# A two-layer hybrid step on one core: the start of the MLP with its second activation sum per tile and a program of its own for the first pair

### Which function is being tuned?

```python
def rmsnorm(x, g):
    r = lax.rsqrt(jnp.mean(x * x, axis=-1, keepdims=True) + NORM_EPS)
    return x * r * g

def layer(x, ...):
    h = rmsnorm(x, g1)
    z = h @ w_in                       # 1024 -> 2824 columns
    ...                                # sliding-window attention, chunkwise mLSTM
    mix = concat([attn, hm], axis=-1)
    x = x + mix @ w_out
    u = rmsnorm(x, g2) @ w_up          # 1024 -> 4096
    x = x + square(relu(u)) @ w_down   # 4096 -> 1024
    return x, ...
```

### What was edited?

The second activation sum is made for each of its four tiles straight from x and the gain, as soon as that x tile is there, with its sign turned (the rounding turns it back). The full-width scaled copies `xn` come after the split copies. For the first pair the two sets of weight sums trade places: `s21`'s values go to the buffers that `s34` uses, and the other way round. ScalarE and VectorE run a program of their own for the first pair, `first_pair`, in which the third and fourth activation sums, their rounding, the first pair's remaining weights and the second pair's weights have a fixed order. The squares of x go to the second to fourth pairs, three, three and two of them, ahead of the fourth `snap` copy. TensorE's products keep their order and number; only what they wait for and which buffers they read in the first pair changes.

```diff
                 t = HALF if n % 2 and k < 4 else T
                 A(xh[:, k, 0:t], x[:, k, 0:t], ACT.Copy, scale=gain(n, k)).then_inc(s_xh, 1)
-                if n % 2:
-                    A(xn[k // 4][:, k % 4, :], x[:, k, :], ACT.Copy, scale=gain(n, k)).then_inc(s_xn, 1)
-
-            def round_sums(l, n, b, lo, hi):
-
-                act.wait_ge(s_tf, 5 * l + n)
-                src = t2f if b == 1 else tf[:, b]
-                A(th[:, b, lo:hi, :], src[:, lo:hi, :], ACT.Copy).then_inc(s_th, 1)
+
+            def whole_tile(n, k):
+                A(xn[k // 4][:, k % 4, :], x[:, k, :], ACT.Copy, scale=gain(n, k)).then_inc(s_xn, 1)
+
+            def round_sums(l, n, b, lo=0, hi=4):
+
+                act.wait_ge(s_tf, 7 * l + n)
+                if b == 1:
+                    A(th[:, b, lo:hi, :], t2f[:, lo:hi, :], ACT.Copy, scale=-1.0).then_inc(s_th, 1)
+                else:
+                    A(th[:, b, lo:hi, :], tf[:, b, lo:hi, :], ACT.Copy).then_inc(s_th, 1)
 
             def rms_of(n):
 
@@ -732,8 +735,8 @@
                     act.wait_ge(*up_loaded(l, g, pi))
...
-                    act.wait_ge(s_su, 4 * u + 3)
+                def up_hi_s21(u, n=3):
+                    act.wait_ge(s_su, 4 * u + n)
                     A(w_tile(w_hi, slot_m + 1), s21[:].rearrange("p a k c -> p (a k) c"), ACT.Copy).then_inc(s_uh, 1)
 
                 def up_hi_s34(u):
@@ -769,16 +772,48 @@
...
 
+                def first_pair():
+
+                    u = UP * l
+                    bank_a, bank = psum[:, 6, 0:HALF], psum[:, bank_c, 0:HALF]
+                    act.wait_ge(s_pr, 7 * u + 1)
+                    act.wait_ge(s_fd, u + 2)
+                    A(snap[:, 0, :], bank_a, ACT.Copy).then_inc(s_snap, 1)
+                    whole_tile(2 * l + 1, 7)
+                    up_hi_s21(u, 4)
+                    act.wait_ge(s_pr, 7 * u + 3)
+                    act.wait_ge(s_fc, u + 2)
+                    A(snap[:, 1, :], bank_a, ACT.Copy).then_inc(s_snap, 1)
+                    round_sums(l, 6, 2)
+                    act.wait_ge(s_pr, 7 * u + 4)
+                    act.wait_ge(s_c22, u + 1)
+                    A(snap[:, 2, :], bank, ACT.Copy).then_inc(s_snap, 1)
+                    up_hi_a22(0)
+                    up_hi_raw(0, 1)
+                    round_sums(l, 7, 3)
+                    act.wait_ge(s_pr, 7 * u + 5)
+                    A(snap[:, 3, :], bank_a, ACT.Copy).then_inc(s_snap, 1)
+                    act.wait_ge(s_pr, 7 * u + 6)
+                    up_hi_s21(u + 1)
+                    up_hi_s34(u + 1)
+                    even_tile(u, 0)
+
+                def squares(k):
+
+                    if k >= 3:
+                        act.wait_ge(s_sa, 6 * l + k - 2)
+                    A((ssum, rms, sqr)[0 if k == 0 else 1 + k % 2][:], x[:, k, :], ACT.Square).then_inc(s_sq, 1)
+
                 def group(g, first=False, last=False):
-                    for pi in range(4):
+                    if first:
+                        first_pair()
+                    for pi in range(int(first), 4):
                         u = UP * l + 4 * g + pi
                         bank_a = psum[:, 6 + pi % 2, 0:HALF]
 
                         act.wait_ge(s_pr, 7 * u + 1)
...
-                        if first and pi == 0:
-                            round_sums(l, 4, 2, 0, 4)
                         up_hi_a22(pi)
                         if pi:
                             odd_tile(u - 1, pi - 1)
...
                         A(snap[:, 2, :], psum[:, bank_c + pi % 2, 0:HALF], ACT.Copy).then_inc(s_snap, 1)
-                        if first and pi == 0:
-                            round_sums(l, 5, 3, 0, 4)
                         if pi < 3:
                             up_hi_s21(u + 1)
                         else:
                             down_hi(g, 1)
+                        if first:
+                            for k in range(3 * pi - 3, min(3 * pi, KT)):
+                                squares(k)
 
                         act.wait_ge(s_pr, 7 * u + 5)
...
                         even_tile(u, pi)
-                        if first:
-                            for k in (2 * pi, 2 * pi + 1):
-                                if k >= 3:
-                                    act.wait_ge(s_sa, 6 * l + k - 2)
-                                A((ssum, rms, sqr)[0 if k == 0 else 1 + k % 2][:], x[:, k, :], ACT.Square).then_inc(s_sq, 1)
                     odd_tile(UP * l + 4 * g + 3, 3)
...
                 n = 2 * l + 1
                 split(g0 + S_WOM + 2)
-                norm_tile(n, 0)
-                norm_tile(n, 1)
-                split(g0 + S_WOM + 3)
-                norm_tile(n, 2)
-                norm_tile(n, 3)
+                for k in range(4):
+                    norm_tile(n, k)
+                    whole_tile(n, k)
+                    if k == 1:
+                        split(g0 + S_WOM + 3)
                 up_hi_s34(UP * l)
-                round_sums(l, 1, 0, 0, 4)
+                round_sums(l, 1, 0)
                 act.wait_ge(s_tile, end_tile(slot_m - 2))
                 up_hi_raw(0, 0)
                 norm_tile(n, 4)
                 norm_tile(n, 5)
+                round_sums(l, 3, 1, 0, 2)
+                whole_tile(n, 4)
+                whole_tile(n, 5)
                 norm_tile(n, 6)
-                round_sums(l, 2, 1, 0, 3)
+                whole_tile(n, 6)
+                norm_tile(n, 7)
+                round_sums(l, 5, 1, 2, 4)
                 act.wait_ge(s_tile, end_tile(slot_m - 1))
-                up_hi_s21(UP * l)
-                norm_tile(n, 7)
-                round_sums(l, 3, 1, 3, 4)
 
                 group(0, first=True)
                 with act.Fori(1, GROUPS - 1) as g:
...
-                def up_sums(g, pi, v):
...
-                    V.tensor_tensor(s21[:, 1], a21, a22, ALU.add).then_inc(s_su, 1)
-                    V.tensor_tensor(s34[:, :, 0:P], a11, a21, ALU.add).then_inc(s_su, 1)
+                    s1, s2, s3, s4 = s21[:, 1], s21[:, 0], s34[:, :, 0:P], s34[:, :, P:2 * P]
+                    if swapped:
+                        s1, s2, s3, s4 = s4, s3, s2, s1
+                    V.tensor_tensor(s1, a21, a22, ALU.add).then_inc(s_su, 1)
+                    V.tensor_tensor(s3, a11, a21, ALU.add).then_inc(s_su, 1)
                     dve.wait_ge(s_su, 4 * u + 1)
-                    V.tensor_tensor(s21[:, 0], s21[:, 1], a11, ALU.add).then_inc(s_su, 1)
+                    V.tensor_tensor(s2, s1, a11, ALU.add).then_inc(s_su, 1)
                     dve.wait_ge(s_su, 4 * u + 3)
-                    V.tensor_tensor(s34[:, :, P:2 * P], s21[:, 0], a12, ALU.add).then_inc(s_su, 1)
+                    V.tensor_tensor(s4, s2, a12, ALU.add).then_inc(s_su, 1)
...
+                def add_square(k):
+                    dve.wait_ge(s_sq, KT * l + k + 1)
+                    if k > 1:
+                        dve.wait_ge(s_sa, 6 * l + k - 1)
+                    V.tensor_tensor(ssum[:], ssum[:], (rms, sqr)[k % 2][:], ALU.add).then_inc(s_sum if k == KT - 1 else s_sa, 1)
+
+                def sum_rounded(b, n, lo=0, hi=4):
+                    dve.wait_ge(s_th, 5 * l + n)
+                    if b == 1:
+                        V.scalar_tensor_tensor(tl[:, b, lo:hi, :], t2f[:, lo:hi, :], -1.0, f(th[:, b, lo:hi, :]),
+                                               ALU.mult, ALU.subtract).then_inc(s_tl, 1)
+                    else:
+                        V.tensor_tensor(tl[:, b, lo:hi, :], tf[:, b, lo:hi, :], f(th[:, b, lo:hi, :]), ALU.subtract).then_inc(s_tl, 1)
+
+                def first_pair():
+
+                    u = UP * l
+                    sum_rounded(0, 1)
+                    dve.wait_ge(s_xn, KT * (l + 1))
+                    V.tensor_tensor(tf[:, 2], xn[1][:, :, HALF:T], xn[0][:, :, HALF:T], ALU.subtract).then_inc(s_tf, 1)
+                    up_lo_s21(u, 3)
+                    sum_rounded(2, 4)
+                    V.tensor_tensor(tf[:, 3], t2f, xn[1][:, :, 0:HALF], ALU.subtract).then_inc(s_tf, 1)
+                    up_lo_a22(u, 0)
+                    up_lo_raw(u + 1, 1)
+                    sum_rounded(3, 5)
+                    dve.wait_ge(s_pr, 7 * u + 2)
+                    dve.wait_ge(s_snap, 4 * u + 1)
+                    dve.wait_ge(s_tl, 5 * (l + 1))
+                    dve.wait_ge(s_tf, 7 * (l + 1))
+                    V.tensor_tensor(mix[:, 0, 0:HALF], psum[:, bank_d, 0:HALF], snap[:, 0, :], ALU.add).then_inc(s_fd, 1)
+                    up_sums(0, 1, u + 1)
+                    dve.wait_ge(s_snap, 4 * u + 4)
+                    V.tensor_tensor(mix[:, 1, HALF:T], snap[:, 3, :], snap[:, 2, :], ALU.add).then_inc(s_c22, 1)
+                    dve.wait_ge(s_pr, 7 * u + 6)
+                    V.tensor_tensor(mix[:, 0, HALF:T], psum[:, bank_c, 0:HALF], snap[:, 1, :], ALU.add).then_inc(s_fc, 1)
+                    up_lo_s21(u + 1)
+                    up_lo_s34(u + 1)
+
```

(97 more changed lines are left out.)

### What did one profiled run look like?

How to read it: one execution, slowest core, us unless ns; L and a number is a source line. 1 busy time by engine, 2 the same in 40 slices (tenths; PEclk the granted TensorE clock), 3 DMA queues, 4 the chain that set the end, 5 groups by cost and what they waited for, 6 DMA issues and landing times.

```text
span 1400.3 us, 24715 instructions
## 1 busy us (share of the span) xinstructions
PE 1335.6 (95%) x10047; PEld 1294.8 (92%) x10047; DVE 920.8 (66%) x1446; ACT 617.7 (44%) x1050; POOL 80.2 (6%) x67
## 2 busy tenths in 40 slices
PE   5999999988899999999999999999789999999997
PEld 5999898888899999999999989889789999999997
DVE  5666787778548467476666777767764755845833
ACT  4334334357517327246242333344571561642832
POOL 2000001100000000000510000110000000000033
PEclk8999999999999999999999999999899999999998
DMA  6321221012122223223152121202131322221311
GB/s 193 91 66 61 68 57 59 22 55 91 61 91 91 91 65 119 87 67 113 46 134 66 62 91 31 61 31 76 46 105 61 91 92 91 90 90 60 120 60 68
DMA packets 116167, 109.20 MB, mean 78 GB/s; under 512 B 21932, under 2 KB 110452, under 8 KB 115956
## 3 DMA queue, kind: packets, MB, share of 16 engines
q1 hardware_dynamic: 109888, 104.60, 24.6%
q10 hardware_dynamic: 6196, 3.45, 0.9%
HBM read 104.24 MB, written 3.81 MB: 77 GB/s over the span
## 4 chain that ended last, share of the span: by engine, by line
PE 81%; DVE 6%; issue 6%; ACT 4%; POOL 1%; DMA 1%; SPq 0%; POOLq 0%; ACTq 0%; DVEq 0%
PE psum L1450 54%; PE psum L1720 7%; PE psum L1722 7%; PE psum L1721 7%; DMA stage<-in_w_in 1%; DVE z L1105 1%; PE psum L1560 1%; PE psum L1680 1%; POOL nq L490 1%; PE psum L1591 0%; PE psum L1587 0%; DVE w_lo L1258 0%; PE psum L1464 0%; PE psum L1578 0%; PE psum L1580 0%
## 5 line engine op out<-in xcount | busy, mean ns | idle before, releaser
L1450 PE MATMUL psum<-hid_h,w_hi 128*128 128x288 f32 x1280 | 279.6, 300 | 3.9 <-issue 3.9
L1450 PE MATMUL psum<-hid_l,w_hi 128*128 128x288 f32 x1280 | 275.9, 298 | 0.0
L1450 PE MATMUL psum<-hid_h,w_lo 128*128 128x288 f32 x1280 | 275.7, 297 | 0.0
L1450 PEld LDWEIGHTS psum<-hid_h,w_hi 128*128 128x128 f32 x1280 | 207.7, 190 | 5.2 <-issue 4.4
L1450 PEld LDWEIGHTS psum<-hid_l,w_hi 128*128 128x128 f32 x1280 | 208.1, 191 | 0.0
L1450 PEld LDWEIGHTS psum<-hid_h,w_lo 128*128 128x128 f32 x1280 | 208.0, 190 | 0.0
L1350 DVE TENSOR_TENSOR tmp<-psum,rms 128x576 f32<-128x576 f32 x64 | 48.5, 757 | 201.4 <-PE psum L1450 201.4
L1450 PE MATMUL psum<-xh,w_hi 128*128 128x288 f32 x736 | 164.3, 305 | 7.8 <-ACT x L568 7.8
L749 ACT ACTIVATE w_hi<-stage 128x1024 fp32r<-128x1024 f32 x64 | 67.8, 1059 | 228.0 <-PE psum L1450 228.0
L1450 PE MATMUL psum<-xh,w_lo 128*128 128x288 f32 x736 | 158.2, 297 | 0.0
L1450 PE MATMUL psum<-xl,w_hi 128*128 128x288 f32 x736 | 158.0, 297 | 0.0
(11 more groups left out here) (305 smaller groups left out, 2644.9 us busy)
## 6 DMA issues: line engine op xcount, KB each, us to landing
stage<-in_w_up SPq DMA_DIRECT2D x32, 1024.0 KB, 5.5
stage<-in_w_down SPq DMA_DIRECT2D x32, 1024.0 KB, 5.0
stage<-in_w_in SPq DMA_DIRECT2D x18, 1024.0 KB, 5.3
stage<-in_w_in SPq DMA_DIRECT2D x16, 256.0 KB, 4.6
stage<-in_w_out SPq DMA_DIRECT2D x8, 512.0 KB, 6.0
stage<-in_w_out SPq DMA_DIRECT2D x4, 1024.0 KB, 5.0
z<-in_x_prompt SPq DMA_DIRECT2D x4, 512.0 KB, 6.0
out<-z SPq DMA_DIRECT2D x4, 512.0 KB, 3.7
```

Of the source, the lines that this page charges most:

```text
L1450: ins = M(acc[t % 2][:, a, :], lhs(w), mov[:, k, a * HALF:(a + 1) * HALF], start=first and n == 0, stop=last and n == 2)
```

### How fast was the old version?

| what | before |
|---|---|
| median of 3 runs | 1403.55 us (1403.13 to 1405.02) |
| profiled execution: time / span | 1402.15 us / 1400.3 us |
| TensorE busy | 1335.6 us, 95% of the span |
| VectorE busy | 920.8 us, 66% |
| ScalarE busy | 617.7 us, 44% |
| mean granted TensorE clock | 0.981 |
| chain that ended last | PE 81%, DVE 6%, issue 6%, ACT 4% |

### Did it help?

Faster: a run takes 1.5% less time than it did.

The changed kernel takes 1382.97 us, before it was 1403.34 us in the same comparison: a ratio of 0.9848 (95% interval 0.9826 to 0.987), 20.4 us less. (One of its four runs took 1814.86 us at a granted clock of 0.666; the ratio leaves it out, the median counts it, and the other three runs have a median of 1382.55 us.) The profiled execution took 1382.44 us with a span of 1380.6 us.

The account below looks back on a forecast made before the run. It took TensorE (95% busy) to set the time, so its waits at the MLP's start count: 5.0 us for the first pair plus 3.6 for the squares, 8.6 per layer, 17 in two, giving 1386.5 us, range 1380.5 to 1394.5.

Parts of the forecast that it names:

- The first wait is VectorE's order; the second product starts near 304.5.: First pair, second product: the last residual add stands behind two roundings; added at about 302, the product starts 3.4 us earlier.
- The seventh product waits for the last sum's low part and for the copies behind it.: First pair, 3.6 us wait: low part (316.76) and copies hold it; the new order puts the next pair's weight sums after.
- New waits of 1.4, 1.2 and 2 us.: Waits the change was to bring before products 5 and 7 of the first pair and in the second pair.
- 5.0 us a layer for the first pair.: Gain at the MLP's start in each layer: 6.3 us of the shift survive, less 1.3 us for clock dips.
- The shift of 6.3 us: The earlier start of the first pair's products that survives the new waits, before 1.3 us is taken off for clock dips.
- 3.6 us a layer for the squares.: Moved squares: 3.3 us wait before their total goes, with about 1.5 us of low clock; pair three loses about 1.2 us.
- Nothing behind is bound by anything but TensorE.: After the MLP's start only TensorE sets the time, so the gain of 8.6 us per layer reaches the end.
- Low clock through two whole pairs, the way to be slower.: Shorter waits keep the clock low for 168 matmuls, some 0.11 us more each, 18 us a layer, near 1412; slower: chance 0.04.

### Why was the prediction nearly right, and which terms were off?

**The main cause.** At the start of each layer's MLP, TensorE waited for short instructions that stood in the wrong place of two engines' lists. In the first layer three waits made 11.9 of 13.7 us. TensorE waited 4.98 us before the second product of the first pair, as VectorE's last residual add stood behind two roundings; 3.62 us before the seventh, as a 0.39 us copy on ScalarE stood behind a rounding that waited 3.83 us for VectorE; and 3.34 us before the total of the squares of x, as the last two squares stood behind the fourth pair's outputs on ScalarE. After the change 7.4 us of waits are left. That is 6.3 us a layer, 12.6 of the 20.4 us. The other 7.8 us, found by subtraction, are matmuls that no longer run at half clock: over the stretch from the end of the first product to the second tile of the down projection, called the MLP's start, the mean granted clock was 0.89 and 0.93 in the two layers before and is 0.97 in both after. By parts of the change: with only the squares of x moved, the kernel took 1391.0 us in place of 1404.24, and the two MLP's starts were 12.2 us shorter; with everything but the squares it took 1395.51 us, and they were 8.0 us shorter.

**"The first wait is VectorE's order; the second product starts near 304.5."** Right. It started at 304.50, the add ahead of it at 301.95 (I had said about 302). In the kernel before, moving that add and the tile split behind it ahead of the roundings, with the second sum still made as before, cut the wait from 4.98 to 1.05 us. So order explains this wait; but 1.36 and 2.15 us then came at the third and fifth products, and the two MLP's starts were only 4.5 us shorter.

**"The seventh product waits for the last sum's low part and for the copies behind it."** Half right. Before, that low part started at 316.76 and ended at 318.12, 3.9 us before the product began at 322.02, and the next pair's weight sums came behind it on VectorE already, so their place there, which I named as the new order, was not what was new: this step failed. The copy on ScalarE is what counted: in the changed kernel, with only ScalarE's weight rounding put back ahead of the copy, the wait grew from 0.85 to 4.70 us, though VectorE had the low part ready 4 us before. A 0.4 us copy had been standing behind a 4 us wait for another engine. Only the 0.85 us that are left are a wait for the low part.

**"New waits of 1.4, 1.2 and 2 us."** Measured 1.44, 0.85 and 1.88 us, and 1.31 us in the third pair where I had 1.2. Waits of an in-order schedule could be counted to some tenths of a us from the durations in the trace.

**"5.0 us a layer for the first pair."** Too much: 4.0 to 4.1 as the mean of the layers (8.0 us for both layers without the squares' move; 8.25 with it, the change against the squares alone). The shift of 6.3 us that I counted at the second pair's third product holds part of the squares' effect: with the squares put back to their old places in the changed kernel, that product waits 3.03 and not 1.88 us.

**"3.6 us a layer for the squares."** This is the term that was furthest off, too small: 6.0 to 6.4 us (the changed kernel against itself with the squares back). I counted the 3.3 us wait and the 1.2 us cost in the third pair. Left out were the 1.15 us between 3.03 and 1.88, three small waits of 0.40 to 0.47 us in pairs three and four (against a new one of 0.38 us), and, of the low clock, about 0.5 us: 1.9 to 2.2 us where I had 1.5. Two squares, 0.57 us from one start to the next, at the end of a pair held ScalarE's next copy each time, not only the total.

**"Nothing behind is bound by anything but TensorE."** Right as far as the timelines show: the tiles of layer 1's down projections come 11.9 us earlier, from the second (381.92 to 370.03) to the last (707.21 to 695.33). At the end of the second layer's first product 11.1 us of it are left (983.38 to 972.31), at the end of its MLP's start the gain is 19.7 us (1059.11 to 1039.40), and the spans differ by 19.7 us.

**Low clock through two whole pairs, the way to be slower.** Did not happen. In each MLP's start the clock still falls once, to half for some 14 matmuls behind the 1.88 us wait (0.83 and 0.82 in two stretches of 5 us of the first layer), and is 1.00 at the other new waits. The time named for this case, 1412 us, does not follow from its own terms: 18 us in each of two layers on top of 1386.5 make about 1422.

The sum was 17 us against 20.4, 1386.5 against 1382.97 us: inside the range, with two terms a layer off by -0.9 and +2.5 us. The errors have opposite signs, so the sum came nearer than its larger term, and that part is luck.

The Trainium skill's page "TensorE: Matmul & The Clock Gate" (Part 1) says that TensorE runs at 1.2 GHz unless recent activity releases it to 2.4. The traces agree in kind: before, the 5 us in which the first wait ended have a granted clock of 0.61, a mean over both levels, after, with 1.56 us of wait, 1.00. But the same wait does not always cost the same. Before the squares' total TensorE waited 3.34 us in layer 1 and 3.35 in layer 2 of one execution; these are the two totals in the timeline of the kernel before:

```profile
365.20 2.29 PE L1464 MATMUL psum<-ssum,io 128*128 128x288 f32 x4 [3.34 <-DVE ssum L1337]
...
1045.05 1.24 PE L1464 MATMUL psum<-ssum,io 128*128 128x288 f32 x4 [3.35 <-DVE ssum L1337]
```

The windows of 5 us behind them, in the same execution (the granted clock is the third number from the end):

```profile
365.00:370.00 5.00, 4.79 (x16) 4.21 (x17) 1.57 (x3) 3.50 (x6) 0.00 (x0) 0.50 0.02 3
...
1045.35:1050.35 5.00, 5.00 (x36) 4.79 (x35) 1.73 (x3) 3.43 (x5) 0.00 (x0) 1.00 0.00 0
```

The clock fell in one and not in the other; the first layer's MLP start was 3.2 us longer (78.89 against 75.73). After, both are 67.09. Two other kernels keep this wait, at 3.33 to 3.35 us: the changed one with the squares put back, and the one before with the last add moved ahead. There the clock fell behind it in both layers (0.66 to 0.68 over the next 5 us). Why it did not fall once stays open.

### What carries over to other kernels?

When a wait on the bottleneck engine ends with a short copy or add on another engine, look at what stands ahead of that instruction in its engine's list, and whether it is itself waiting for a third engine: here, moving a 0.39 us copy ahead of such a wait took TensorE's wait from 4.70 to 0.85 us, of which 1.7 us a layer were left as a gain, as a later wait came in its place. Side work that nobody needs soon, like a sum of squares, belongs where the engine would idle anyway, and not between a finished product and the copy of it that the bottleneck needs; look for its small waits as well as for the large one at its end. The Trainium skill ("Perfetto Trace Analysis", Optimizing Scalar/DVE Operations) says that engines that aren't saturated but cause bubbles elsewhere may finish sooner if instructions are broken up; here VectorE was 66% busy, and the change breaks the second sum into four where it was two, but no run isolates that from its order.

### What was not expected of the hardware?

In the kernel before, waits of 3.34 and 3.35 us ahead of the total of the squares were followed by a granted clock of 0.50 once and of 1.00 once, in one execution of one program; in two other kernels four waits of 3.33 to 3.35 us at this place were all followed by a fall (0.66 to 0.68 over 5 us). And in the changed kernel a wait of 1.88 us, with shorter ones of 1.56, 1.44 and 0.85 us in the 20 us ahead of it, was followed in both layers by half clock (0.83 and 0.82 in two stretches of the first, 0.73 and 0.92 in the second), where a single wait of 1.31 us later was not.
